# Reading the page numbers of a paged latent cache: one register load for each page, or one for each sample

**Trace summary.** The page is one execution under the profiler, slowest core; times in us unless marked ns, Lnnn a source line. Parts: engine busy times, 40 slices in busy tenths (PEclk is TensorE's granted clock), DMA queues, the critical chain, the costliest instruction groups (busy, mean ns, idle before and its releaser), DMA issues.

```text
span 2684.2 us, 54325 instructions
## 1 busy us (share of the span) xinstructions
PE 2520.8 (94%) x20379; PEld 2450.0 (91%) x20379; DVE 1647.9 (61%) x2621; ACT 1101.7 (41%) x1515; POOL 254.5 (9%) x339
## 2 busy tenths in 40 slices
PE   5989978999999999997889889978999999999998
PEld 5988978999999999997879668978999999999997
DVE  5889567664566556656863445467664566556654
ACT  4367444443343334434532323344443344334433
POOL 1033130000000000013120000130000000000012
PEclk8999989999999999998997989889999999999999
DMA  6544544555555555554532631444555555555552
GB/s 210 183 131 141 177 137 142 179 180 180 174 178 188 181 181 179 179 181 117 154 101 94 173 94 48 133 133 144 178 179 183 173 177 188 184 180 178 178 184 71
DMA packets 435810, 425.57 MB, mean 159 GB/s; under 512 B 37308, under 2 KB 424468, under 8 KB 435432
## 3 DMA queue, kind: packets, MB, share of 16 engines
q1 hardware_dynamic: 432088, 415.63, 48.8%
q0 software_dynamic: 3200, 6.06, 0.7%
q10 hardware_dynamic: 432, 2.66, 0.3%
HBM read 420.86 MB, written 3.95 MB: 158 GB/s over the span
## 4 chain that ended last, share of the span: by engine, by line
PE 81%; DVE 8%; issue 4%; SPq 3%; POOL 2%; ACT 1%; DMA 0%; DVEq 0%; POOLq 0%; ACTq 0%
PE acc L1577 25%; PE acc L1578 25%; PE acc L1579 25%; DVE f L1266 2%; DVE lo L1044 2%; DVE ssum L1056 1%; SPq L573 1%; SPq L570 1%; SPq L571 1%; PE mis L1901 1%; DVE xnl L1073 1%; ACT hi L720 1%; PE mis L1900 1%; POOL aa L639 0%; POOL aa L637 0%
## 5 line engine op out<-in xcount | busy, mean ns | idle before, releaser
L1044 DVE TENSOR_TENSOR lo<-raw,hi 128x1024 fp32r<-128x1024 f32 x752 | 908.3, 1223 | 811.7 <-ACT hi L720 810.8
L720 ACT ACTIVATE hi<-raw 128x1024 fp32r<-128x1024 f32 x752 | 786.1, 1055 | 908.7 <-PE acc L1579 907.1
L1577 PE MATMUL acc<-xnh,hi 128*128 128x264 f32 x3664 | 1056.4, 288 | 64.6 <-issue 29.8
L1579 PE MATMUL acc<-xnh,lo 128*128 128x264 f32 x3664 | 1052.4, 287 | 0.0
L1578 PE MATMUL acc<-xnl,hi 128*128 128x264 f32 x3664 | 1051.0, 287 | 0.0
L1577 PEld LDWEIGHTS acc<-xnh,hi 128*128 128x128 f32 x3664 | 703.4, 192 | 70.5 <-issue 47.0
L1578 PEld LDWEIGHTS acc<-xnl,hi 128*128 128x128 f32 x3664 | 703.8, 192 | 0.3
L1579 PEld LDWEIGHTS acc<-xnh,lo 128*128 128x128 f32 x3664 | 699.0, 191 | 0.0
L1577 PE MATMUL acc<-hh,hi 128*128 128x264 f32 x2112 | 601.7, 285 | 0.0
L1579 PE MATMUL acc<-hh,lo 128*128 128x264 f32 x2112 | 601.6, 285 | 0.0
L1578 PE MATMUL acc<-hl,hi 128*128 128x264 f32 x2112 | 600.5, 284 | 0.0
(11 more groups left out here) (302 smaller groups left out, 2033.1 us busy)
## 6 DMA issues: line engine op xcount, KB each, us to landing
raw<-in_w_ffn_g SPq DMA_DIRECT2D x192, 512.0 KB, 4.4
raw<-in_w_ffn_u SPq DMA_DIRECT2D x192, 512.0 KB, 3.6
raw<-in_w_ffn_d SPq DMA_DIRECT2D x192, 512.0 KB, 4.2
raw<-in_w_rg_in SPq DMA_DIRECT2D x64, 512.0 KB, 5.0
raw<-in_w_rg_o SPq DMA_DIRECT2D x32, 512.0 KB, 4.2
raw<-in_w_mla_o SPq DMA_DIRECT2D x32, 512.0 KB, 3.4
cpage_h<-in_cache_kv_latent SPq DMA_DIRECT2D x48, 256.0 KB, 2.5
raw<-in_w_dkv SPq DMA_DIRECT2D x8, 512.0 KB, 3.7
```

The lines of the kernel that those rows point to most:

```text
L720: act.activation(hi[:, c % SPLIT, :, 0:n], raw[:, c % RAW, :, 0:n], ACT.Copy).then_inc(s.hi_ready, 1)
L1044: dve.tensor_tensor(lo[:, c % SPLIT, :, 0:n], raw[:, c % RAW, :, 0:n], hi[:, c % SPLIT, :, 0:n].bitcast(F32), ALU.subtract).then_inc(s.lo_ ...
L1577: pe.matmul(out, wh, xh, start=start, stop=False)
L1579: return pe.matmul(out, wl, xh, start=False, stop=stop)
```

**Old kernel.**

- time, median of 3 runs: 2687.05 us (2679.49 to 2691.43)
- the profiled execution: its own time / its span: 2686.01 us / 2684.2 us
- TensorE busy, matmul / weight load: 2520.8 us (94%) / 2450.0 us (91%)
- VectorE / ScalarE / GpSimd busy: 1647.9 us (61%) / 1101.7 us (41%) / 254.5 us (9%)
- chain that ended last: PE 81%, DVE 8%, issue 4%, SPq 3%
- SyncE lines in that chain: L573 1%, L570 1%, L571 1%
- granted TensorE clock, mean: 0.966

**Task.**

```python
c_past = cache_kv_latent[page_table].reshape(dbsz, -1, KV_LORA)     # (8, 1024, 512)
kr_past = cache_k_rope[page_table].reshape(dbsz, -1, ROPE_DIM)      # (8, 1024, 64)

def sample_attention(q_lat, q_rope, c_new, kr_new, c_past, kr_past):
    s_past = (einsum('bqhc,bkc->bhqk', q_lat, c_past)
              + einsum('bqhr,bkr->bhqk', q_rope, kr_past)) * ATTN_SCALE
    ...
    p = softmax(concatenate([s_past, s_new], -1), -1)
    return einsum('bhqk,bkc->bqhc', p[..., :past], c_past) + ...
```

**Modification.** The loop over a sample's eight pages no longer reads a number in each pass. All eight are read at the head of `pages`, and this stands ahead of the wait for the slot.

```diff
             def pages(b):
 
+                _, numbers = nc.values_load_multi_w_load_instructions(
+                    ptab[0:1, PAGES * b:PAGES * b + PAGES], engines=[mybir.EngineType.SP], min_val=0, max_val=PHYS - 1)
                 if b >= 3:
                     sp.wait_ge(s.s_out, b - 2)
-                for g in range(PAGES):
-                    page = sp.value_load(ptab[0:1, PAGES * b + g:PAGES * b + g + 1], min_val=0, max_val=PHYS - 1)
+                for g, page in enumerate(numbers):
                     sp.dma_start(page_rows(b, g), ccache[ds(page, 1), :, :].rearrange("a k c -> k (a c)"))\
                         .then_inc(s.page_in[b % 3][g], 16)
                     sp.dma_start(kpage[:, b % 3, g, :], kcache[ds(page, 1), :, :].rearrange("a k c -> k (a c)"))\
```

**Predicted.** The prediction took SyncE's instruction queue to pace the page-loading stage. Saving 56 x 0.27 = 15 us, less seven wider loads at about 0.4 us, gave 12 us net: 2687 - 12 = 2675 us, range 2665 to 2685.

**Effect.** The kernel needs nearly the same time, 0.45% less.

The kernel with the change takes 2673.44 us (median of 20 runs, 2667.25 to 2680.38) against 2685.62 us for the kernel before (20 runs, 2677.57 to 2692.69). The ratio is 0.9955, with a 95% interval of 0.9948 to 0.9963, or 10 to 14 us less.

The account below looks back on a forecast made before the run.

Parts of the forecast that it names:

- SyncE's queue bounds the stage: Page loading of samples 1 to 7: SyncE's instruction queue sets the pace, not TensorE or DMA, at 1.61 us per page.
- the gain lasts to the end: Stages after page loading: their weights are ahead of them, so the 12 us should reach the end, 2687 to 2675 us.
- the place ahead of the wait brings little: Head of `pages`: the wait for the slot ends nothing, so moving the load ahead of it gains little by itself.
- The sum of 12 us: SyncE's queue: 56 x 0.27 = 15 us saved, less seven wider loads at about 0.4 us each, 12 us net.
- the checks stay and only move: SyncE's queue: the 152 ns bounds check stays once per number, moving ahead of the wait; if cheaper, about 2670 us.
- TensorE caps the gain near 16 us: Page-loading stage: TensorE waited 12.2 and 16.4 us for rope keys; beyond some 16 us the stage is its own.
- The way to a loss: Block ahead of a sample's first transfer: costs more than the loads replaced, say 0.5 us in each of seven samples, 2690 us.

**Why the prediction was right in its sum, and where its terms were off.**

**The cause.** The kernel is faster because SyncE's instruction queue paces the stage that loads the pages of samples 1 to 7, and one wide load for each sample takes less time on that queue than eight narrow ones. Counted on the queue, from issue to issue:

| kernel | us per sample on the queue | time, us | ratio to before |
|---|---|---|---|
| before: narrow load and check for each page | 12.9 | 2683.56 | 1 |
| eight narrow loads in a block ahead of the wait | 12.7 | 2682.89 | 1.000 |
| the change: one wide load, eight checks, ahead of the wait | 10.9 | 2673.44 (beside 2685.62) | 0.9955 |
| the wide load behind the wait | 10.9 | 2673.31 | 0.9961 |
| narrow loads in their old place, no bounds checks | 10.6 | 2669.78 | 0.9952 |
| the wide load, no bounds checks | 8.8 | 2666.80 | 0.994 |

The time goes with the queue time and not with the place or the grouping, until TensorE is the limit in the last row. With the loads hoisted but still narrow the kernel took 2682.89 us, no gain that stands out of the noise, and its stage lasted 97.2 us at the granted clock of 0.98 that the changed kernel also had, so the clock is not the cause either. With the bounds checks left out in the old loop, and nothing else, the kernel gained 12.9 us, as much as by the wide load.

**That SyncE's queue bounds the stage** was right. The stage went from 98.8 to 88.0 us, and the stretch behind it stayed at 1115.8 and 1116.0 us, so the forecast that the gain lasts to the end held too.

**That the place ahead of the wait brings little** was right: with the wide load behind the wait the kernel took 2673.31 us, and SyncE waits for no slot in the trace before or after the change.

**The sum of 12 us was met, but partly by luck.** The forecast took 56 x 0.27 us for the narrow loads, less 7 x 0.4 us for the wide ones. On the queue, with the gaps around it, a narrow load costs 1.32 - 1.03 = 0.29 us (a page without a check, less its two issues alone), and a wide one 0.57 us (what remains between samples when the checks are left out as well). The two errors nearly cancel: 56 x 0.29 - 7 x 0.57 = 12.2 us. Two terms were missing. The checks became cheaper by moving into a block, which adds about 1.9 us and makes 14.1 us on the queue. Against this, issues were held longer, by 2.1 us in all, and the last rope keys took 4.42 us from issue to landing instead of 2.54, 1.9 us more. That leaves 10.1 us; the stage in the traces became 10.8 us shorter, and the medians lie 12.2 us apart. With the wide load behind the wait the last landing took 3.17 us, so this term is not a fixed one. What holds the issues is not shown, and closer pages alone do not explain it: with narrow loads in a block, where pages also follow at 1.03 us, the held time was 3.5 us in all, less than the 4.7 us before.

**That the checks stay and only move** was right in their number, 64, but not in their price on the queue. With them left out of the old loop a page took 1.32 us instead of 1.61, so each cost 0.29 us there. With them left out of the block it shrank from 2.62 to 0.57 us, so each costs (2.62 - 0.57) / 8 = 0.256 us there. Both are more than their two records, 147 to 152 ns and 18 ns, show. The difference over 56 pages is the 1.9 us that the sum left out.

**That TensorE caps the gain near 16 us** was right. With the wide load and the checks left out as well, a sample took 8.8 us on the queue instead of 12.88, so the queue offered 7 x (12.88 - 8.8) = 28 us in seven samples, and the kernel gained 16 (13 to 19), a ratio of 0.994. TensorE's wait for rope keys, 12.2 us before, was gone, and SyncE waited 2.6 us for slots that TensorE had yet to free.

**The way to a loss**, that the block ahead of a sample's first transfer costs more than it saves, did not come about. The block is real: sample 1's first transfer goes out at 1472.37 us and not at 1470.32, 2.05 us later. But each page then makes up 0.58 us, so the fifth page is already ahead (1476.54 us, against 1476.82). Even the block of narrow loads, 4.4 us long, lost nothing in the whole, as the pages behind it make up for it in the same way: a sample takes 12.7 us on the queue, against 12.9 before.

**A rule beside it.** The Trainium skill ("DMA: Bandwidth & Descriptors", section "Latency and other measured facts") gives a register load (`tensor_load`) a floor of about 600 ns. These traces differ: one number from the table in SBUF took 268 ns and eight took 525 ns, and the measurement decides.

**What to carry to other kernels.**

Where a queue that issues transfers is the chain, count from issue to issue and not by the durations of its records: loads, checks and the gaps around them all add up, and 0.29 us for each of 56 pages became 16 us on the queue. Put small reads into one wide instruction, and before expecting more from that queue, read how long the consumer waits for it: TensorE's waits, 12 to 16 us, were the whole gain that could be had. Moving an instruction ahead of a wait brings nothing where that wait ends nothing.

**What the runs showed of the hardware.**

- A register load of eight numbers takes about as long as two loads of one: 525 ns against 268 ns. An estimate from these two, if each further number costs the same, is (525 - 268) / 7 = 37 ns for each. On SyncE's queue, with gaps, it is 0.57 us against 0.29 us.
- A bounds check of a register value costs about 0.26 to 0.29 us of SyncE's queue, though its two records show 0.165 to 0.17 us.
- The median landing of a page grew as pages followed more closely, and not with the mean rate of the stage. At 1.61 us from page to page (169 GB/s) the 256 KB of latents took 2.5 us and the 32 KB of rope keys 2.3 us; at 1.32 us (checks left out, 202 GB/s) both took 2.8 us; at 1.03 us both took 3.0 us after the change (190 GB/s) and 2.9 us with narrow loads in a block (172 GB/s).
- Some issues were held for 1 to 2 us instead of 0.33 us in every trace; what holds them was not tried.
